# Far values of the prompt attention by 24 transfers inside SBUF per head pair instead of eight transposes and two copies

## The diff under test

The far values of a pair are no longer transposed from the channels. `at_values` makes the near values `vn` alone, after step 1, and SyncE's queue then copies their rows into `v_far`: for each of the six blocks that hold far keys and each of the four residues one transfer of 32 rows of 512 bytes, from every fourth partition of `vn` to 32 adjoining partitions of `v_far`. TensorE waits for all 24 transfers of a pair ahead of the far products of step 3. In the queue the transfers of pair w + 1 stand ahead of the load of pair w + 2.

```diff
-V_STEPS = (1, 4)
-V_GRAN, P_GRAN, GRAN = {0: [0, 1, 2, 3]}, {}, 4
+V_STEP = 1
+V_GRAN, P_GRAN, GRAN = {0: [0, 1]}, {}, 2
...
+        FAR_DMAS = RES * (KD - 2)
...
+        far_v = Resumed(lru_in[1], 80 * (T_XA // 2))
...
+            def far_values(w):
+
+                sy.wait_ge(at_even, copied(V_GRAN[w][0]))
+                sy.wait_ge(at_odd, copied(V_GRAN[w][1]))
+                if w >= 2:
+                    sy.wait_ge(at_pv, PER * (w - 1))
+                past(sy, far_v, 16 * FAR_DMAS * w)
+                for b in range(KD - 2):
+                    for x in range(RES):
+                        sy.dma_start(v_far[w % 2][RQ * (b % 4):RQ * (b % 4) + RQ, b // 4, x], vn[x:P:RES, w % 2, b]).then_inc(far_v.sem, 16)
...
             sy.wait_ge(yos_out, 16)
             sy.wait_ge(lru_stored, 16 * T_XA)
+            far_values(0)
             for w in range(HP):
+                if w + 1 < HP:
+                    far_values(w + 1)
                 if w + 2 < HP:
                     at_load(w + 2)
                 if w < K_B:
...
-            def at_values(w, k):
-
-                to = vn[:, w % 2, 0:4] if k == 0 else v_far[w % 2][:, 0]
-                act.wait_ge(at_t, V_GRAN[w][k] + 1)
+            def at_values(w):
+
+                act.wait_ge(at_t, V_GRAN[w][0] + 1)
                 if w >= 2:
                     act.wait_ge(at_pv, PER * (w - 1))
-                s.activation(to.rearrange("p j m -> p (j m)"), ps[:, 4, :], ACT.Copy).then_inc(at_even, 1)
+                s.activation(vn[:, w % 2, 0:4].rearrange("p j m -> p (j m)"), ps[:, 4, :], ACT.Copy).then_inc(at_even, 1)
...
-            def at_values(w, k):
-
-                to = vn[:, w % 2, 4:8] if k == 1 else v_far[w % 2][0:HD, 1]
-                dve.wait_ge(at_t, V_GRAN[w][k] + 1)
+            def at_values(w):
+
+                dve.wait_ge(at_t, V_GRAN[w][1] + 1)
...
-                v.tensor_copy(to.rearrange("p j m -> p (j m)"), ps[0:to.shape[0], 5, :]).then_inc(at_odd, 1)
+                v.tensor_copy(vn[:, w % 2, 4:8].rearrange("p j m -> p (j m)"), ps[:, 5, :]).then_inc(at_odd, 1)
...
-            def at_values(w, ks):
+            def at_values(w):
                 te.wait_ge(at_in[w % 2], 48 * (w // 2 + 1))
                 v = pair_of(w)[:, 2]
-                for k in ks:
-                    n = V_GRAN[w][k]
+                for k, n in enumerate(V_GRAN[w]):
                     bank_free(n)
                     for j in range(4):
-                        if k < 2:
-                            tokens = v[:, P * (4 * k + j):P * (4 * k + j) + P]
-                        elif k == 2:
-                            tokens = v[:, j:RES * P:RES]
-                        else:
-                            tokens = v[:, RES * P + j:RES * (P + HD):RES]
-                        mm = pe.transpose(ps[0:tokens.shape[1], 4 + n % 2, P * j:P * j + P], tokens, ident[:])
+                        mm = pe.transpose(ps[:, 4 + n % 2, P * j:P * j + P], v[:, P * (4 * k + j):P * (4 * k + j) + P], ident[:])
                     mm.then_inc(at_t, 1)
...
             def at_far(g):
                 w, s = g // PER, g % PER
+                if s == 3:
+                    past(te, far_v, 16 * FAR_DMAS * (w + 1))
...
-            at_values(0, range(4))
+            at_values(0)
...
-                if g % PER in V_STEPS and g // PER + 1 < HP:
-                    k = 2 * V_STEPS.index(g % PER)
-                    at_values(g // PER + 1, (k, k + 1))
+                if g % PER == V_STEP and g // PER + 1 < HP:
+                    at_values(g // PER + 1)
```

More of the change, by code:

```diff
@@ L161 @@
     GRAN += 2
-    if _g % PER in V_STEPS and _g // PER + 1 < HP:
-        V_GRAN.setdefault(_g // PER + 1, []).extend((GRAN, GRAN + 1))
+    if _g % PER == V_STEP and _g // PER + 1 < HP:
+        V_GRAN[_g // PER + 1] = [GRAN, GRAN + 1]
         GRAN += 2
@@ L1467, in _ @@
             at_exps(0)
-            for k in (0, 2):
-                at_values(0, k)
+            at_values(0)
             for g in range(1, AHEAD - 1):
@@ L1475, in _ @@
                 at_copy(g)
-                if g % PER in V_STEPS and g // PER + 1 < HP:
-                    at_values(g // PER + 1, 2 * V_STEPS.index(g % PER))
+                if g % PER == V_STEP and g // PER + 1 < HP:
+                    at_values(g // PER + 1)
                 if g >= NG - 2:
@@ L2157, in _ @@
             at_maxima(1)
-            for k in (1, 3):
-                at_values(0, k)
+            at_values(0)
             for g in range(2, AHEAD):
@@ L2169, in _ @@
                     at_denominators(g + AHEAD - 1)
-                if g % PER in V_STEPS and g // PER + 1 < HP:
-                    at_values(g // PER + 1, 2 * V_STEPS.index(g % PER) + 1)
+                if g % PER == V_STEP and g // PER + 1 < HP:
+                    at_values(g // PER + 1)
                 if g % PER == 4:
```

## The program it belongs to

```python
DILATED_GROUPS = ((128, 1), (512, 4), (2048, 16))
def dilated_window_attention(q, k_new, v_new, k_past, v_past):
    ...
    for w, d in DILATED_GROUPS:
        ...
        s = jnp.einsum('brnqhc,brnkhc->brnhqk', qg, kb, preferred_element_type=jnp.float32) * scale
        ...
        s = jnp.where(mask[None], s, NEG_INF)
        m = jnp.max(s, axis=-1, keepdims=True)
        p = jnp.exp(s - m)
        den = jnp.sum(p, axis=-1)
        o = jnp.einsum('brnhqk,brnkhc->brnqhc', p, vb.astype(jnp.float32)) / den_t[..., None]
        ...
    out = jnp.sum(alpha[..., None] * o_all, axis=0) / jnp.sum(alpha, axis=0)[..., None]
```

## Baseline

| | |
|---|---|
| median of three runs | 1926.0 us |
| the profiled execution's own time | 1926.81 us |
| its span | 1925.0 us |
| TensorE busy (matmul) | 1876.3 us, 97% of the span |
| VectorE, ScalarE, GpSimd busy | 63%, 37%, 35% |
| chain that ended last | PE 84%, DVE 9%, POOL 2%, issue 2%, ACT 2%, DMA 1% |
| the attention's stretch, 744 to 880 us | PE busy 130.73 of 136.00 us, DVE 90.61, ACT 88.02, POOL 60.71; DMA share 0.34 |
| 780 to 800 us | PE 20.00 of 20.00 us, DVE 13.75, ACT 12.51, POOL 8.58, granted clock 1.00 |
| 745 to 757 us | PE 8.86 of 12.00 us, granted clock 0.86 |
| far products of pair 0 to those of pair 1 | 764.65 to 786.37 us: 21.72 us for a pair |
| the far values' copies | ScalarE six of 0.60 us, VectorE six of 0.68 us |

### Its profile

One profiled execution on the slowest core, in us unless ns is written; L12 is line 12 of the kernel. 1 busy time (PEld: TensorE's weight loads), 2 busy tenths in 40 slices (PEclk: granted clock), 3 DMA queues, 4 the chain that ended last, 5 costly groups with the idle time before them and its releaser, 6 DMA issues.

```text
span 1925.0 us, 35832 instructions
## 1 busy us (share of the span) xinstructions
PE 1876.3 (97%) x15164; PEld 1779.9 (92%) x15164; DVE 1217.7 (63%) x1508; ACT 711.8 (37%) x948; POOL 674.5 (35%) x345
## 2 busy tenths in 40 slices
PE   8999999999999999999999999899999999999996
PEld 8999999989989897768999999899999999999995
DVE  8899652346444545664445736885655675878988
ACT  6312212243443435663100134423444445433332
POOL 0022111221111213443456640137677761432504
PEclk9999999999999999999999999999999999999998
DMA  5422434766676653322354332433433467655333
GB/s 174 114 97 77 138 103 114 245 221 204 207 235 189 223 184 110 113 79 101 124 179 144 127 124 77 136 140 110 147 134 144 170 203 256 207 187 189 135 113 136
DMA packets 185366, 294.01 MB, mean 153 GB/s; under 512 B 36960, under 2 KB 128352, under 8 KB 181632
## 3 DMA queue, kind: packets, MB, share of 16 engines
q1 hardware_dynamic: 178304, 265.88, 42.6%
q10 hardware_dynamic: 6912, 25.96, 3.4%
HBM read 212.76 MB, written 76.92 MB: 150 GB/s over the span
## 4 chain that ended last, share of the span: by engine, by line
PE 84%; DVE 9%; POOL 2%; issue 2%; ACT 2%; DMA 1%; SPq 0%; DVEq 0%; POOLq 0%; ACTq 0%
PE ps L2591 37%; PE ps L3089 25%; PE ps L2972 3%; PE ps L2936 2%; PE ps L3043 2%; PE ps L2857 2%; PE ps L2820 1%; PE ps L2763 1%; PE ps L2866 1%; PE ps L2606 1%; PE ps L2744 1%; PE ps L2897 1%; PE ps L2848 1%; DVE stage L2301 1%; PE ps L2725 1%
## 5 line engine op out<-in xcount | busy, mean ns | idle before, releaser
L1130 POOL TENSOR_TENSOR w_lo<-w_raw,w_hi 128x1024 fp32r<-128x1024 f32 x48 | 121.7, 2534 | 623.6 <-ACT w_hi L1279 623.6
L2591 PE MATMUL ps<-op_hi,w_hi 128*128 128x352 f32 x1392 | 309.0, 330 | 0.1
L2591 PE MATMUL ps<-op_lo,w_hi 128*128 128x352 f32 x1392 | 301.8, 325 | 0.0
L2591 PE MATMUL ps<-op_hi,w_lo 128*128 128x352 f32 x1392 | 300.2, 323 | 0.0
L2591 PEld LDWEIGHTS ps<-op_hi,w_hi 128*128 128x128 f32 x1392 | 233.5, 188 | 15.2 <-issue 13.2
L2591 PEld LDWEIGHTS ps<-op_lo,w_hi 128*128 128x128 f32 x1392 | 237.6, 188 | 0.0
L2591 PEld LDWEIGHTS ps<-op_hi,w_lo 128*128 128x128 f32 x1392 | 236.8, 188 | 0.0
L1353 ACT ACTIVATE stage<-ps 128x1056 f32<-128x1056 f32 x48 | 50.5, 1053 | 280.7 <-PE ps L2591 280.7
L1137 POOL TENSOR_TENSOR w_hi<-w_raw,zeros 128x1024 fp32r<-128x1024 f32 x26 | 65.3, 2513 | 172.4 <-DMA w_raw<-in_w 73.8
L3089 PE MATMUL ps<-do_hi,w_hi 128*128 128x264 f32 x560 | 114.0, 285 | 2.4 <-DVE w_lo L2425 1.0
L3089 PE MATMUL ps<-do_lo,w_hi 128*128 128x264 f32 x560 | 113.2, 284 | 0.0
(11 more groups left out here) (464 smaller groups left out, 4641.8 us busy)
## 6 DMA issues: line engine op xcount, KB each, us to landing
w_raw<-in_w SPq DMA_DIRECT2D x101, 512.0 KB, 4.0
t_raw<-tmp_h SPq DMA_DIRECT2D x28, 1056.0 KB, 5.2
kc<-in_k_cache SPq DMA_DIRECT2D x48, 448.0 KB, 5.3
vc<-in_v_cache SPq DMA_DIRECT2D x48, 448.0 KB, 6.0
out_keep<-stage ACTq DMA_DIRECT2D x24, 528.0 KB, 2.7
tmp_gate_d<-stage ACTq DMA_DIRECT2D x24, 528.0 KB, 4.1
gate_t<-tmp_gate_d SPq DMA_DIRECT2D x24, 528.0 KB, 3.6
tmp_h<-o_t SPq DMA_DIRECT2D x18, 528.0 KB, 3.1
```

The costliest lines, as they stand in the source:

```text
L1130: pool.tensor_tensor(lo, w_raw[:, b], hi.bitcast(F32), ALU.subtract).then_inc(w_split[b], 1)
L2591: mm = pe.matmul(ps[:, 3 * dst + q, 0:BLK], w[:, b, w0 + n], x[:, k, q * BLK:(q + 1) * BLK], start=(n == 0 and part == 0), stop=(n == len( ...
```

## On the chip

The edit cost 2.2% of the run time.

The kernel became slower: 1967.08 us (median of five runs, 1965.37 to 1967.88) against 1923.63 us for the kernel before in the same comparison (1922.67 to 1927.68). The ratio is 1.0219, with a 95% interval of 1.0208 to 1.0230, so some 42 us were lost. The profiled execution took 1967.29 us, its span is 1965.5 us. TensorE's busy time hardly changed, 1878.1 us instead of 1876.3, though some 8 us of transposes are gone: what they gave, TensorE lost again by running at its lower clock behind its waits (the same instructions kept it busy for 1866.3 us in a kernel without these waits, the fourth experiment). The difference to the kernel before is idle time, and it lies in the attention.

What follows compares the result with a forecast made beforehand. The prediction took TensorE, busy 20.00 of 20 us, to set the pace in the prompt attention. Waits losing 7 + 4.5 us against 7 gained made about 4 us slower: 1930 us, range 1920 to 1944.

Steps and rivals of the forecast that it cites:

- The removed transposes give about 7 us: Prompt attention on TensorE: one transpose group of 1.02 us less in five pairs, about 5 us, plus 2 us in pair 0.
- The row of 1.98 us: Profile row for pair 0's last eight value transposes before the steps, read as 1.98 us including the wait for the bank's copy.
- An issue costs 0.55 us, 13.2 us per pair: SyncE's queue: each of the 24 added transfers per pair takes 0.55 us to issue, 13.2 us per pair.
- both rows that were to bound it: Issue times of other transfers in SyncE's queue, 0.43 us and 2.69 / 4 = 0.67 us, between which 0.55 us was taken.
- TensorE waits about 7 us for the far values of pair 0: Pair 0: transfers start at about 754.6 us, land near 770.4; TensorE wants them 2 us before 764.65, waiting about 7 us.
- The load of pair 2 comes late, 4 to 5 us more: Pair 1's transfers hold the queue until 781; pair 2's load lands near 787, and TensorE waits 4 to 5 us more.
- Later pairs run close to balance, 20.9 us of loop against 20.7 of TensorE: Later pairs: issue 13.2, load 1.3, landing 4.4, transposes and copies 2 make 20.9 us, against 21.7 less 1.02 per pair.
- The strongest way to the other side, 0.43 us for an issue: SyncE's queue: at 0.43 us per issue the second wait vanishes, the first shrinks to about 4 us, leaving 1922 us.
- at 0.65 us the queue paces each pair: SyncE's queue: at 0.65 us per issue each pair would also be paced by the queue, with the time near 1943 us.

Runs made afterwards that it cites:

- the fourth experiment: Changed kernel with only 6 of the 24 transfers per pair, residue 0's values read for all four residues: 1920.0 us, ratio 0.9976 to the kernel before.

## Review

### Why the direction was right and the size was not

The main cause of the slowdown: SyncE's queue needs 0.71 us to issue one of the 24 small transfers, 17.0 us per pair, and the load of the pair after next stands behind them. Load, transposes, copies and transfers thus form a loop of 27.6 to 28.9 us, and a pair that took 21.7 us on TensorE now takes about 28. With 16 transfers instead of 24 for the same bytes the ratio to the kernel before fell from 1.0219 to 1.0079; with the load put ahead of the 24 transfers and nothing else changed it fell to 1.0114; with both, to 1.0012. With half the bytes in each of the 24 transfers it stayed, at 1.0218.

The forecast was 4 us slower, at 1930 us; 42 us were lost, outside the range of 1920 to 1944. Point by point:

- *The removed transposes give about 7 us.* About right. With only 6 of the 24 transfers, so that nothing waits for them, the kernel took 1920.0 us, 4.6 us less than the kernel before by the ratio (0.9976; 2.7 to 6.4 us), and its profiled span was 8.1 us shorter (1916.9 against 1925.0); the forecast lies between the two. Each pair took 20.60 instead of 21.72 us, about the 1.02 us read from the row of the transposes, and the far products of pair 0 began 2.9 us earlier where 2 were forecast. The row of 1.98 us behind those 2 was misread: it holds no wait for the bank's copy, which stood ahead of it with 2.50 us; the eight transposes themselves took 1.98 us, at a granted clock of 0.50 (747.70 to 749.60 us of the kernel before).
- *An issue costs 0.55 us, 13.2 us per pair.* This is the first step that failed: 0.71 us and 17.0 us were measured, above both rows that were to bound it, 0.43 and 0.67 us. Most issues take 0.59 us with 0.05 us behind them, 0.64 us in all; a few take 1.2 to 1.7 us. The two rows were of other transfers: the 0.43 us belonged to a store of 96 KB from 128 partitions to DRAM. Size did not help to tell: 16 KB take longer than 512 KB, 1.48 / 3 = 0.49 us in the same queue.
- *TensorE waits about 7 us for the far values of pair 0.* The mechanism was right, the wait was 10.75 us, mostly for the same reason. Those transfers started when forecast, at 754.9 us. (By the forecast's own times, 770.4 less 762.65, the wait would have been 7.8 us.)
- *The load of pair 2 comes late, 4 to 5 us more.* Right in kind; the wait was 9.55 us. 48 issues took 35.42 us and not 26.4, and the last transfer of the load landed 7.3 us after it was issued and not 4.4; TensorE, delayed more itself, came later too.
- *Later pairs run close to balance, 20.9 us of loop against 20.7 of TensorE.* This step cost most. The loop was seen and its terms were listed, 13.2 of issue + 1.3 for the load + 4.4 to land + 2 for transposes and copies; measured were 17.1 + 1.0 + 8.0 + 2.8 = 28.9 us. The landing was mis-sized nearly as much as the issue: 4.4 us is the median of all transfers of the load, but the values go out last of three and TensorE waits for them, 7.9 us from issue to landing. That was no effect of the change; the slowest of each three had taken 6.5 to 8.7 us before. The transposes took 1.97 us of the 2.8, because TensorE, idle for 4.8 us or more ahead of them, ran them at its lower clock (granted 0.50 from 798.80 to 800.90 us). A loop at balance has no slack: whatever its terms exceed shows in every pair. So four loads in a row were awaited, 9.55, 5.48, 4.84 and 5.73 us, and not one.
- *Not in the sum: the lower clock behind a wait.* From the first value transposes to pair 5's far products the changed kernel needed 49.4 us more than the one with 6 of the 24 transfers: 37.3 us of it is more idle time of TensorE (39.8 against 2.6) and 12.1 us are the same instructions at the lower clock (127.5 us busy against 115.4). Not all of the 12.1 us lengthened the kernel: the slow stretch behind pair 0's wait lay within the time until the load of pair 2 landed, while the slow transposes lie in the loop and cost 0.9 us in each turn.
- *The strongest way to the other side, 0.43 us for an issue.* It did not come. (Its sum was off: by the forecast's own times pair 0 would still have waited 4.9 us and not 4, which leaves 1924 us and not 1922.) The forecast's own sentence that at 0.65 us the queue paces each pair was the case that came, and worse: with the other terms as listed that makes a turn of 23.3 us, and 1943 us were put to it; up to 28.9 us a turn came, and 1967.

Two statements of the Trainium skill bear on this. "DMA: Bandwidth & Descriptors", section "Issuing engines are not separate DMA queues", calls the time that it takes an engine's sequencer to initiate a DMA "usually small relative to the DMA itself". Here the trace disagrees in what counts: one issue is 0.71 us against 1.8 us to land, but landings overlap and issues do not, so 24 of them cost 17.0 us and their landing 1.8 us once. The same page of the Trainium skill, section "Rules for kernel authors", advises to coalesce many small transfers into one large one; the runs agree, 16 transfers instead of 24 for the same bytes gave back about 27 us.

### What to carry to other kernels

Price a row of small transfers by their count times the queue's issue time of one, and add it to everything that stands behind them in that queue; their bytes and the share of the DMA engines told nothing of it here. When queue work that depends on a load is put ahead of the next load, write down the loop that it closes (issue, landing of the last awaited transfer and not the median of all, the work that makes the data ready) and compare it with the pace of the engine that was the limit: put the load first, or leave real slack. A saving of 1 us per pair on the busiest engine is worth little against 17 us on a queue, even one that had been issuing for only some 5.8 of the 21.7 us of a pair. And price a wait of TensorE by more than its length: in the kernel with 16 transfers and the load first, a wait of 4.87 us was followed by 3.9 us lost at the lower clock.

### What the runs showed of the hardware

- The issue time in SyncE's queue does not follow the size: 0.59 us (median) for transfers of 16 KB and for those of 8 KB inside SBUF, 0.61 us where half of them carried 32 KB, and 0.43 us (median; 0.35 to 0.99) for the loads of 512 KB from DRAM.
- A few of the 24 issues of a pair take 1.2 to 1.7 us instead of 0.59 (two in each of pairs 0, 1, 2 and 4); they make the mean 0.71 us. What they wait for was not found.
- Three transfers of 512 KB each, issued one behind the other, did not land alike: over the five loads of the attention the median was 4.4 us and the slowest of each three 6.5 to 8.7 us before the change, 5.0 and 6.6 to 7.9 us after it.
- Behind the idle times of 4.84 to 10.75 us in the changed kernel the granted clock was 0.50: eight transposes took 1.97 us instead of 1.09, and the far products 4.21 instead of 2.54. With the load put first, far products behind a wait of 2.47 us took 4.20 us as well, at a granted clock of 0.51. A wait of TensorE can thus cost more than its idle time shows.
